# The last chunk of the second FFN: four output blocks computed as two units of seven products instead of four plain jobs

## The diff under test

The down projection of the second FFN's chunk of three becomes two units of seven products and four rests each; the first FFN's stays four plain jobs. In these units the seven products cover the chunk's first two hidden blocks, and the rests the third, the newest; so the rests are moved behind p6, and the transposes of the newest block behind p5, with VectorE's multiply ahead of its first difference. The block sums of the hidden operand, which the units need, are split late in the unit before. In the very last unit the last rest is cut by token tile, and the first tile's part stands ahead of p4. The blocks are stored in the order 1, 0, 3, 2. A staging buffer of its own for the hidden operand is replaced by an existing one.

The diff, cut to its core (planner, stores, TensorE, ScalarE, VectorE, in that order):

```diff
 UNIT_OPS = 15
 KINDS = {16: ("p1", "p5", "p2", "up", "up", "p6", "up", "up", "p7", "p3", "gate", "gate", "p4", "gate", "gate"),
-         12: ("p1", "p5", "p2", "up", "p6", "up", "p7", "p3", "gate", "p4", "gate")}
+         12: ("p1", "p5", "p2", "p6", "up", "p7", "up", "p3", "gate", "p4", "gate")}
 PLACES = {"p1": 0, "p5": 4, "p2": 3, "p6": 4, "p7": 2, "p3": 1, "p4": 3}
 MADE = {"p5": 1, "p6": 3, "p7": 2, "p4": 4}
...
+    def plain(layer, ch):
+
+        return layer == 0 and ch == len(CHUNKS) - 1
+
+    PAIRED = [(layer, ch) for layer in range(DEPTH) for ch in range(len(CHUNKS)) if not plain(layer, ch)]
+    YSUM = {key: n for n, key in enumerate(PAIRED)}
+
+    def sums_due(layer, i, late):
+
+        ch = chunk_of(i)
+        u0, u1 = CHUNKS[ch]
+        return i == u1 - 1 and not plain(layer, ch) and late == (u1 - u0 < 4)
...
             kd = (u1 - u0) * BK
-            if ch < len(CHUNKS) - 1:
-                plan.unit(("down", layer, ch, 0), 2, kd, mixes=False)
-                plan.unit(("down", layer, ch, 1), 0, kd, mixes=False)
+            if plain(layer, ch):
+                for nb in range(NJ):
+                    plan.job(("down", layer, ch, nb), DOWN_PAIRS[nb], kd, on_vector=True)
                 continue
-            for nb in range(NJ):
-                plan.job(("down", layer, ch, nb), DOWN_PAIRS[nb], kd, on_vector=True)
+            first = 2 if (u1 - 1) % 2 else 0
+            plan.unit(("down", layer, ch, 0), first, kd, mixes=False)
+            plan.unit(("down", layer, ch, 1), 2 - first, kd, mixes=False)
...
-            for nb in range(NJ - 1):
-
-                _, pair, uses = JOB[("down", 1, len(CHUNKS) - 1, nb)]
+            def store_block(nb, pair, uses):
+
                 sp.wait_ge(pair_read[pair], uses + 1)
                 sp.dma_start(out.rearrange("(t p) n -> p t n", p=P)[:, :, blk(nb)],
                              xs[:, :, blk(nb)]).then_inc(stored, 16)
+
+            _, _, uses, g = UNIT[("down", 1, len(CHUNKS) - 1, 0)]
+            store_block(1, 1, uses[1])
+            store_block(0, g, uses[g])
+            _, _, uses, g = UNIT[("down", 1, len(CHUNKS) - 1, 1)]
+            store_block(3, 1, uses[1])
             for n, (t, a, b) in enumerate(LAST_PARTS):
-                c = slice((NJ - 1) * NB + a, (NJ - 1) * NB + b)
+                c = slice(2 * NB + a, 2 * NB + b)
...
                 n, o, uses, g = UNIT[name]
                 gate0, gate1 = pairs[g][0][:, :], pairs[g][1][:, :]
                 up0 = pairs[1][0][:, :]
+                newest = ((u1 - u0) * BK - 3 * SK) // SLOT_K
+                ends = layer == 1 and u1 == NF and half == 1
...
                         product(o + i, up0, yT_hi[:, 0:SK, tok(1)], yT_lo[:, 0:SK, tok(1)], True)
+                        if half == 0 and newest == 0:
+                            y_transposes(layer, u1 - 1)
                     elif kind == "p2":
                         pe.wait_ge(seeded, 2 * n + 1)
                         product(o + i, gate0, yT_hi[:, SK:2 * SK, tok(0)], yT_lo[:, SK:2 * SK, tok(0)])
                         pe.wait_ge(seeded, 2 * n + 2)
-                        if half == 0:
-                            y_transposes(layer, last)
+                        if half == 0 and newest:
+                            y_transposes(layer, u1 - 1)
...
                     elif kind == "p4":
+                        if ends:
+                            last_rest(o + i + 1, g, 0)
                         product(o + i, gate1, yT_hi[:, SK:2 * SK, tok(1)], yT_lo[:, SK:2 * SK, tok(1)])
+                    elif ends and i == len(KINDS_OF[n]) - 1:
+                        last_rest(o + i, g, 1)
                     else:
-                        if half == 0 and kind == "up" and rests[kind] == 2:
+                        if half == 0 and kind == "up" and rests[kind] == newest:
                             for t in range(TT):
 
-                                _, b, read = GROUP[("y", layer, last, t)]
+                                _, b, read = GROUP[("y", layer, u1 - 1, t)]
                                 pe.wait_ge(t_read[b], read + 1)
                         rest(o + i, rests[kind], 1 if kind == "up" else g, y_hi, y_lo)
                         rests[kind] += 1
 
-            def last_slots(job, n):
-
-                s0, pair, _ = JOB[job]
-                for t, a, b in LAST_PARTS:
-                    for s in (s0 + n - 2, s0 + n - 1):
-                        r = TILE_AT[s]
-                        low_done(pe, s)
-                        for kk in range(SLOT_K):
-                            k, at = SLOT_K * (s - s0) + kk, r + kk
-                            o = pairs[pair][t][:, a:b]
-                            end = s == s0 + n - 1 and kk == SLOT_K - 1
-                            nc.tensor.matmul(o, y_hi(k, t), w_hi[:, at, a:b], start=False, stop=False)
-                            nc.tensor.matmul(o, y_hi(k, t), w_lo[:, at, a:b], start=False, stop=False)
-                            mm = nc.tensor.matmul(o, y_lo(k, t), w_hi[:, at, a:b], start=False, stop=end)
-                    mm.then_inc(part_done, 1)
+            def last_rest(o, g, t):
+
+                r = TILE_AT[o]
+                low_done(pe, o)
+                for kk in range(SLOT_K):
+                    k = 2 * SK + SLOT_K + kk
+                    b = pairs[g][t][:, :]
+                    nc.tensor.matmul(b, y_hi(k, t), w_hi[:, r + kk, :], start=False, stop=False,
+                                     skip_group_check=True)
+                    nc.tensor.matmul(b, y_hi(k, t), w_lo[:, r + kk, :], start=False, stop=False,
+                                     skip_group_check=True)
+                    mm = nc.tensor.matmul(b, y_lo(k, t), w_hi[:, r + kk, :], start=False, stop=(kk == SLOT_K - 1),
+                                          skip_group_check=True)
+                mm.then_inc(part_done, 1)
...
+                p6, p7, end = op(n, "p6"), op(n, "p7"), o + len(KINDS_OF[n])
                 highs(at, o + 3)
                 if half == 0:
                     silus(layer, CHUNKS[ch][1] - 1)
                 seed_gate(o, g)
-                highs(o + 3, o + 5)
+                highs(o + 3, p6)
                 seed_up(o)
-                highs(o + 5, o + 6)
+                highs(p6, p6 + 1)
                 if half == 0:
                     y_highs(layer, CHUNKS[ch][1] - 1)
-                highs(o + 6, o + 8)
+                highs(p6 + 1, p6 + 3)
                 if half:
                     act.wait_ge(pair_read[1], UNIT[names[n - 1]][2][1] + 1)
-                highs(o + 8, o + 9)
-                snapshot(0, o + 6, g)
-                highs(o + 9, o + 12)
-                snapshot(1, o + 9, g)
-                highs(o + 12, o + 15)
-                return o + 15
+                highs(p6 + 3, p6 + 4)
+                snapshot(0, p6 + 1, g)
+                highs(p6 + 4, p7 + 4)
+                snapshot(1, p7 + 1, g)
+                highs(p7 + 4, end)
+                return end
...
                 if before is not None:
                     y_highs(layer, before)
+                    if sums_due(layer, i, False):
+                        y_sum_highs(layer, chunk_of(i))
...
                 highs(o + 8, o + 9)
                 snapshot(0, o + 6, g)
+                if before is not None and sums_due(layer, i, True):
+                    y_sum_highs(layer, chunk_of(i))
...
                 n, o, _, _ = UNIT[name]
+                p6, p3, end = op(n, "p6"), op(n, "p3"), o + len(KINDS_OF[n])
+                next_follows = UNIT_BASE[n + 1:n + 2] == [end]
                 lows(at, o + 2)
+                if half == 0 and end - o < UNIT_OPS:
+                    multiply(layer, CHUNKS[ch][1] - 1)
                 dve.wait_ge(t_made, 4 * n + 1)
                 remake(4, 1, 4)
                 lows(o + 2, o + 3)
                 if half:
                     add_gates(n - 1)
-                else:
+                elif end - o == UNIT_OPS:
                     multiply(layer, CHUNKS[ch][1] - 1)
-                lows(o + 3, o + 6)
+                lows(o + 3, p6 + 1)
                 if half == 0:
                     y_lows(layer, CHUNKS[ch][1] - 1)
                 dve.wait_ge(t_made, 4 * n + 3)
                 dve.wait_ge(s_loaded[3], 16 * (n + 1))
                 remake(3, 3, 4)
-                lows(o + 6, o + 12)
-                first_sum(n + 1)
-                lows(o + 12, o + 13)
-                second_sum(n + 1)
-                lows(o + 13, o + 14)
+                lows(p6 + 1, p3 + 2)
+                if end - o == UNIT_OPS:
+                    lows(p3 + 2, p3 + 3)
+                at = max(p3 + 2, end - 3)
+                if next_follows:
+                    first_sum(n + 1)
+                lows(at, at + 1)
+                if next_follows:
+                    second_sum(n + 1)
+                lows(at + 1, at + 2)
                 add_ups(n)
-                lows(o + 14, o + 15)
-                return o + 15
```

(107 more changed lines are left out.)

## The program it belongs to

```python
D_MODEL = 2048; SEQ = 256; DEPTH = 2
D_FF = -(-8 * D_MODEL // (3 * 256)) * 256        # 5632

def swiglu_ffn(h, w_gate, w_up, w_down):
    return (jax.nn.silu(h @ w_gate) * (h @ w_up)) @ w_down

        h = rms_norm(x, ffn_norm_g[layer])
        x = x + swiglu_ffn(h, ffn_w_gate[layer], ffn_w_up[layer], ffn_w_down[layer])
```

## Baseline

| | |
|---|---|
| median of 3 runs | 2037.81 us (2036.51 to 2040.74) |
| the profiled execution's own time | 2036.56 us |
| its span | 2034.8 us |
| TensorE busy | 2018.4 us (99%), 9424 matmuls |
| VectorE busy | 1720.9 us (85%) |
| ScalarE busy | 1216.1 us (60%) |
| granted TensorE clock | 9 (90% or more of full speed) in all 40 slices |
| DMA | 394.20 MB, mean 194 GB/s |

### Profiler output for the unedited kernel

One profiled execution on the slowest core, in us unless ns is written; L12 is line 12 of the kernel. 1 busy time (PEld: TensorE's weight loads), 2 busy tenths in 40 slices (PEclk: granted clock), 3 DMA queues, 4 the chain that ended last, 5 costly groups with the idle time before them and its releaser, 6 DMA issues.

```text
span 2034.8 us, 23860 instructions
## 1 busy us (share of the span) xinstructions
PE 2018.4 (99%) x9424; PEld 1681.3 (83%) x9424; DVE 1720.9 (85%) x1433; ACT 1216.1 (60%) x1328; POOL 252.5 (12%) x166
## 2 busy tenths in 40 slices
PE   9999999999999999999999999999999999999999
PEld 8888787888888888888888878888888888888887
DVE  5788889999989999887787785689998989999864
ACT  6688656665566665655654554466665566655652
POOL 3777600000000000000022105410000000000000
PEclk9999999999999999999999999999999999999999
DMA  7544465656655656656455646556656565556554
GB/s 253 182 124 125 145 239 190 207 199 201 214 194 201 208 206 204 209 203 232 133 199 186 221 163 220 173 174 207 207 186 224 201 215 186 196 199 221 179 176 146
DMA packets 207119, 394.20 MB, mean 194 GB/s; under 512 B 10016, under 2 KB 20640, under 8 KB 207008
## 3 DMA queue, kind: packets, MB, share of 16 engines
q1 hardware_dynamic: 206432, 392.21, 57.4%
q10 hardware_dynamic: 576, 0.47, 0.1%
HBM read 390.54 MB, written 2.10 MB: 193 GB/s over the span
## 4 chain that ended last, share of the span: by engine, by line
PE 85%; DVE 10%; DMA 2%; ACT 1%; issue 1%; DVEq 0%; POOL 0%; ACTq 0%; POOLq 0%
PE pair L884 11%; PE pair L888 11%; PE pair L886 11%; PE pair L868 9%; PE pair L872 9%; PE pair L870 9%; PE pair L802 6%; PE pair L804 6%; PE pair L803 6%; DVE w_lo L1922 4%; DVE s_raw L2334 2%; PE tbank L902 2%; DMA w_raw<-in_sc_in 2%; ACT w_hi L1365 1%; PE pair L822 1%
## 5 line engine op out<-in xcount | busy, mean ns | idle before, releaser
L1365 ACT ACTIVATE w_hi<-s_raw 128x2048 fp32r<-128x2048 f32 x238 | 455.3, 1915 | 288.9 <-PE pair L888 235.5
L1922 DVE TENSOR_TENSOR w_lo<-s_raw,w_hi 128x2048 fp32r<-128x2048 f32 x238 | 542.6, 2289 | 82.3 <-ACT w_hi L1365 82.0
L1365 ACT ACTIVATE w_hi<-w_raw 128x1024 fp32r<-128x1024 f32 x468 | 479.2, 1055 | 217.4 <-PE pair L888 59.1
L1922 DVE TENSOR_TENSOR w_lo<-w_raw,w_hi 128x1024 fp32r<-128x1024 f32 x403 | 514.0, 1297 | 102.3 <-ACT w_hi L1365 101.2
L2334 DVE TENSOR_TENSOR s_raw<-s_raw 128x2048 f32<-128x2048 f32 x136 | 312.5, 2301 | 14.1 <-DMA s_raw<-in_w_down 7.5
L884 PE MATMUL pair<-w_hi,xT_hi 128*128 128x512 f32 x832 | 324.2, 390 | 0.2
L888 PE MATMUL pair<-w_hi,xT_lo 128*128 128x512 f32 x832 | 323.9, 389 | 0.0
L886 PE MATMUL pair<-w_lo,xT_hi 128*128 128x512 f32 x832 | 323.7, 389 | 0.0
L708 POOL TENSOR_TENSOR w_lo<-w_raw,w_hi 128x1024 fp32r<-128x1024 f32 x65 | 168.9, 2602 | 1064.6 <-ACT w_hi L1365 1064.2
L884 PEld LDWEIGHTS pair<-w_hi,xT_hi 128*128 128x128 f32 x832 | 156.2, 188 | 33.5 <-issue 1.0
L888 PEld LDWEIGHTS pair<-w_hi,xT_lo 128*128 128x128 f32 x832 | 156.2, 188 | 32.6
(11 more groups left out here) (243 smaller groups left out, 3301.3 us busy)
## 6 DMA issues: line engine op xcount, KB each, us to landing
w_raw<-in_w_down SPq DMA_DIRECT2D x112, 512.0 KB, 5.3
s_raw<-in_w_gate SPq DMA_DIRECT2D x44, 1024.0 KB, 5.1
s_raw<-in_w_up SPq DMA_DIRECT2D x44, 1024.0 KB, 5.3
w_raw<-in_w_up SPq DMA_DIRECT2D x88, 512.0 KB, 6.5
w_raw<-in_w_gate SPq DMA_DIRECT2D x88, 512.0 KB, 4.3
s_raw<-in_w_down SPq DMA_DIRECT2D x32, 1024.0 KB, 5.1
w_raw<-in_sc_in SPq DMA_DIRECT2D x64, 512.0 KB, 4.6
w_raw<-in_w_in SPq DMA_DIRECT2D x52, 512.0 KB, 4.3
```

Of the source, the lines that this page charges most:

```text
L1365: nc.scalar.activation(w_hi[:, tiles_of(o), :], raw(o), ACT.Copy).then_inc(w_hi_ready, 1)
L1922: nc.vector.tensor_tensor(w_lo[at], raw(o), w_hi[at].bitcast(F32), ALU.subtract).then_inc(w_lo_dve, 1)
```

## A guess before measuring

The prediction took TensorE to bound the stretch: 24 fewer matmuls save 5.4 us, late VectorE operands add about 8.8 us of waits, net +3.4 us, giving 2041.0 us, range 2034.5 to 2045.0.

## Measured

About level: a run takes 0.24% more time than it did.

The changed kernel takes 2043.3 us (median of 10 runs, 2039.11 to 2045.55); the kernel before takes 2037.12 us in 10 runs. The ratio is 1.0024, with a 95% interval from 1.0014 to 1.0035: 4.9 us slower (2.9 to 7.1 us). The two medians lie 6.2 us apart, inside that interval; the text goes by the ratio.

What follows compares the result with a forecast made beforehand.

Steps and rivals of the forecast that it cites:

- 24 matmuls off TensorE's path, 5.4 us: Last down projection: the plain chunk needs 288 matmuls, the two units 264; the change removes 24, 5.4 us, and adds none.
- The tail from the last matmul to the end: End of the kernel, add and store: claimed to stay as before the change.
- A wait of 2.7 us ahead of p2: First unit's second product: VectorE's multiply waits for silus behind p2's copy; low part ends at 9.2 us, TensorE wants it at 6.5.
- VectorE then works 47 us without a gap: Both units: VectorE works 47 us unbroken, up to the low part of the second unit's first up rest, at 50.8 us.
- Waits of 8.8 us in sum, net 3.4 us slower: Last down projection: 5.4 us saved against about 8.8 us of new TensorE waits, net +3.4 us.
- 66.4 was said: Last down projection before the change: the plain chunk with its transposes ends at 66.4 us.
- 69.8 was said: Last down projection after the change: seven operations of 2.72 us remain after 50.8 us, so TensorE ends at 69.8 us.
- The most likely outcome: Whole kernel: a time within 0.2% of the one before, chance 0.42; slower by over 0.2% had 0.38, faster 0.20.

## Looking back

### Why the prediction was right, and where its steps were not

The measured cause is that VectorE cannot deliver the operands of the two units in time. Seven products of block differences save TensorE 24 matmuls, but raise VectorE's work in the changed down projection from 32.3 to 59.7 us, beside 60.5 us of TensorE; the waits that follow, about 9.8 us, are more than the 5.4 us saved. From its first matmul's start to its last one's this stretch, the chunk, took 65.95 us before and 70.27 us after.

Three places were then mended with all arithmetic kept: the order (VectorE's multiply behind p2's low part instead of ahead of it, and what follows from that), the ring of operand tiles (moved on by four, so that no operand skips tiles), and ScalarE's copy of p6's operand (ahead of a copy that waits for p5's end). The chunk then took 65.98 us, just as the plain one, and the kernel's time was not told from that of before (ratio 0.9999, 0.9988 to 1.0011). With six of VectorE's differences cut to a quarter of their columns on top of that, the chunk took 62.60 us. So of the 9.8 us of waits 4.3 us were in the three places, three quarters of six differences cost 3.4 us with these mended, and 2.1 us remain.

- *24 matmuls off TensorE's path, 5.4 us.* Right: 9424 matmuls became 9400, each still 0.227 us from start to start. The tail from the last matmul to the end stayed at 3.87 us, as was said.
- *A wait of 2.7 us ahead of p2, since the multiply waits for the silus and the silus for p2's copy.* Right: 2.72 us, with VectorE starting again 3.43 us after the unit before, where 3.4 was said. With this order alone undone the chunk became only 2.1 us shorter, because 1.9 us of wait came back ahead of p6.
- *VectorE then works 47 us without a gap and ends its low part for the second unit's first up rest 50.8 us after the unit before.* The point in time was right within 0.5 us: it ended at 51.25 us. The way there was not, since two errors cancelled. VectorE had two idle stretches of 2.6 us in sum, from ScalarE's copies that waited for skipped tiles in the ring, which the prediction did not see. And its passes cost less than their durations: a 2.29 us pass is followed by the next one after 2.20 us (1972.13 to 1974.33), and a 1.22 us pass after 1.13 or 1.14 us, so, other than was said ahead of the prediction, VectorE's instructions overlap a little, and the busy time is not quite their price. The Trainium skill, page "Perfetto Trace Analysis", section "Optimizing Scalar/DVE Operations", says that the latency of an instruction in the profile contains a part that overlaps the next one; the trace agrees, with some 0.09 us here. The sum of durations over-priced VectorE by about 2 us.
- *Waits of 8.8 us in sum, net 3.4 us slower.* The term was too small: the chunk's waits were about 9.8 us and its net loss 4.3 us. Counted as the prediction does, with the last matmul's own 0.227 us, the plain chunk took 66.2 us where 66.4 was said, and the two units 70.5 us where 69.8 was said. The unit ahead of the chunk, which makes the hidden operand's sums and the first two differences, lost 0.6 us more, and the prediction gave it no price. Together the two losses, read from one execution of each kernel, have the size of the measured 4.9 us (2.9 to 7.1 us). The median of 2043.3 us is 2.3 us above the forecast of 2041.0 us and inside its range. The most likely outcome was said to be a time within 0.2% of the one before (0.42, against 0.38 for slower); the ratio of 1.0024 lies just beyond that bound, with an interval on both sides of it.
- *Not seen at all:* ScalarE's copy of p6 stands behind the one that seeds the up banks with p5's sum, and so waits for p5. In the changed kernel this was hidden behind VectorE's lateness; it showed when VectorE's work was cut with order and ring mended, as two waits of 1.6 and 2.35 us.

What stays open is how much of the lost time the order, the ring and the copy each own, since they hide one another: alone, the order was worth 2.1 us and the ring 1.5 us (3.2 us at the full clock), together 3.8 us, with the copy 4.3 us.

### What to carry to other kernels

A scheme that trades matmuls for operand sums moves work to the engine that prepares operands; its price is read in the stretch where it acts, as that engine's work against the bottleneck's (here 32 to 60 us, beside 60.5), not from a busy share of 85% over the whole span. When both are nearly equal there is no slack left for a wait in a queue, so each place where the preparing engine stands still (for a silu, for room in a ring, for a copy behind another one) turns into a wait of the bottleneck. And where several such places lie behind one another, removing one shows the next: with order, ring and lighter differences together the chunk still took 66.2 us, which seemed to speak against the main cause until the copy of p6 had been moved as well (62.6 us).

### What the runs showed of the hardware

TensorE's clock fell behind some of its waits, and not behind others of the same length. With the ring moved, the eight transposes and the wait between p5 and p2 (1974.8 to 1978.55) were followed by nine matmuls some 0.43 us apart, at a granted clock of 0.56 over that stretch, so mostly at the lower level of 1.2 GHz; that cost about 1.7 us. With order and ring mended and six differences cut to a quarter, a wait of 2.35 us was followed by eight such matmuls (granted clock 0.54 from 2011.5 to 2015.0), about 1.6 us. In the changed kernel itself the same transposes and the same wait of 2.72 us left the clock at 1.00, and with the order alone mended so did the transposes and a wait of 1.9 us. So a wait of TensorE may cost more than its length; what decides it, these runs do not show. The Trainium skill, page "TensorE: Matmul & The Clock Gate", section "Back-to-back issue gap", gives the gap between two single matmuls at the low clock as their columns over 1.2, in ns, which for 512 columns makes an estimate of 427 ns; the 0.43 us of these traces agree.

The profiled execution after the change is not typical in this: in eight of that kernel's ten executions the mean granted clock is 0.999, as in the trace with the ring moved, and in the profiled one and one other it is 1.000. So most of the ten may hold such a loss, which no figure taken from this one trace contains; they are not the slower ones of the ten (median 2042.8 us, against 2043.46 and 2044.31 us), and none of them was profiled.
